# Decode step with mLSTM and sparse attention on one core: the VectorE take-out of a tile's attention output moved from before the weight scaling of a head pair to after it

### Which function is being tuned?

```python
def nsa_core(q, q_rot, t, kv_c, cmp_end, fetch, n_sel, kv_win, s_win, gates):
    s_c = jnp.einsum('bqhgd,bnhd->bqhgn', q, kv_c[:, :, 0]) * scale
    p_c = masked_softmax(s_c, (cmp_end[None, :] <= t[:, None])[None, :, None, None, :])
    o_c = jnp.einsum('bqhgn,bnhd->bqhgd', p_c.astype(q.dtype), kv_c[:, :, 1])
    ...
    s_s = jnp.einsum('bqhgd,bqhsd->bqhgs', q_rot, ks) * scale
    p_s = masked_softmax(s_s, (pos_s <= t[None, :, None, None])[:, :, :, None, :])
    o_s = jnp.einsum('bqhgs,bqhsd->bqhgd', p_s.astype(q.dtype), vs)
    ...
    s_w = jnp.einsum('bqhgd,bshd->bqhgs', q_rot, kv_win[:, :, 0]) * scale
    p_w = masked_softmax(s_w, mask_w[None, :, None, None, :])
    o_w = jnp.einsum('bqhgs,bshd->bqhgd', p_w.astype(q.dtype), kv_win[:, :, 1])
    return gates[..., 0:1] * o_c + gates[..., 1:2] * o_s + gates[..., 2:3] * o_w
...
y = jnp.concatenate([h_m * jax.nn.silu(z_m), o_n * jax.nn.silu(z_n)], axis=-1) @ w_out
```

### What does the change do?

On VectorE, `take_outputs(i - 1)` stood between the maxima and the scaling of pair 8i+2. It now stands at the head of the next step: after that scaling and after `shift_compressed(i + 1)`, and before the maxima of pair 8i+3. Nothing is added or taken out, and the instructions of the other engines stay as they are.

```diff
             for p in range(NT * PAIRS):
                 i = p // PAIRS
+                if p % PAIRS == 2 and i:
+                    take_outputs(i - 1)
                 if p + 1 < NT * PAIRS:
                     for h in range(KVH):
                         max_of(p + 1, h)
-                    if p % PAIRS == 1 and i:
-                        take_outputs(i - 1)
                     for h in range(KVH):
                         scale(p + 1, h)
                 if i + 1 < NT and p % PAIRS == SHIFT:
                     shift_compressed(i + 1)
```

### What did one profiled run look like?

One profiled execution on the slowest core, in us unless ns is written; L12 is line 12 of the kernel. 1 busy time (PEld: TensorE's weight loads), 2 busy tenths in 40 slices (PEclk: granted clock), 3 DMA queues, 4 the chain that ended last, 5 costly groups with the idle time before them and its releaser, 6 DMA issues.

```text
span 1079.0 us, 14564 instructions
## 1 busy us (share of the span) xinstructions
PE 1036.1 (96%) x5353; PEld 620.3 (57%) x5353; DVE 473.4 (44%) x1041; ACT 335.4 (31%) x816; POOL 68.0 (6%) x173
## 2 busy tenths in 40 slices
PE   4999999999999999999999999999999899999997
PEld 3556664444445555578675555666656688445443
DVE  5454333100112222232345888777766466453542
ACT  5421110000001111111104677667766542122121
POOL 1000000000000001112001010100200410000000
PEclk9999999999999999999999999999999999999999
DMA  9402001030402124163101300000020658533512
GB/s 320 180 2 77 1 7 72 0 100 1 81 0 92 28 40 97 35 122 67 55 1 46 106 7 2 1 2 1 2 79 2 155 168 237 176 118 106 168 47 77
DMA packets 83917, 77.49 MB, mean 72 GB/s; under 512 B 29362, under 2 KB 68446, under 8 KB 83782
## 3 DMA queue, kind: packets, MB, share of 16 engines
q1 hardware_dynamic: 72470, 61.84, 19.0%
q10 hardware_dynamic: 11376, 14.72, 5.4%
HBM read 66.59 MB, written 14.10 MB: 75 GB/s over the span
## 4 chain that ended last, share of the span: by engine, by line
PE 86%; DVE 6%; DMA 2%; ACT 2%; issue 2%; SPq 1%; ACTq 0%; DVEq 0%
PE PS L2140 28%; PE PS L2133 14%; PE PS L2382 9%; PE PS L2196 7%; PE PS L2215 6%; PE PS L2228 6%; PE PS L2069 2%; PE PS L2202 1%; DMA WR<-in_w_out 1%; PE PS L2055 1%; PE PS L2411 1%; DMA out_s_C<-GM 1%; SPq L728 1%; PE PS L2138 1%; PE PS L2097 1%
## 5 line engine op out<-in xcount | busy, mean ns | idle before, releaser
L2140 PE MATMUL PS<-WR,XT 128*128 128x512 f32 (+1 forms) x768 | 306.9, 558 | 0.0
L2140 PEld LDWEIGHTS PS<-WR,XT 128*128 128x128 f32 x768 | 144.4, 191 | 147.3 <-issue 144.2
L2133 PE MATMUL PS<-XT,WR 128*128 128x352 f32 x576 | 173.0, 460 | 2.1 <-ACT QN L1046 2.1
L2133 PEld LDWEIGHTS PS<-XT,WR 128*128 128x128 f32 x576 | 108.7, 191 | 61.0 <-ACT QN L1046 2.6
L1616 DVE TENSOR_REDUCE XT<-PS 128x1 f32<-128x640 f32 (+7 forms) x128 | 84.4, 701 | 27.2 <-PE PS L2202 26.7
L2196 PE MATMUL PS<-KTR,XT 64*128 64x512 f32 (+3 forms) x352 | 79.1, 508 | 0.4 <-ACT XT L1176 0.2
L1176 ACT ACTIVATE XT<-PS,XT 128x640 f32<-128x640 f32 (+7 forms) x96 | 66.7, 701 | 9.0 <-DVE XT L1616 8.8
L2215 PE MATMUL PS<-cst,XT 128*128 128x128 f32 x396 | 61.9, 280 | 4.3 <-DVE XT L1627 3.2
L2382 PE MATMUL PS<-WR,KT 128*128 128x512 f32 x128 | 61.0, 599 | 1.6 <-DMA WR<-in_w_out 1.6
L2382 PE MATMUL PS<-WR,QT 128*128 128x512 f32 x128 | 61.2, 599 | 0.0
L1627 DVE TENSOR_SCALAR XT<-XT,small 128x640 f32<-128x640 f32 (+7 forms) x96 | 53.8, 560 | 3.5
(11 more groups left out here) (471 smaller groups left out, 1212.3 us busy)
## 6 DMA issues: line engine op xcount, KB each, us to landing
WR<-in_w_in SPq DMA_DIRECT2D x24, 512.0 KB, 7.7
WR<-in_cache_kv_cmp SPq DMA_DIRECT2D x56, 128.0 KB, 2.5
MT<-row_factors ACTq DMA_DIRECT2D x16, 256.0 KB, 7.0
WR<-in_w_in SPq DMA_DIRECT2D x32, 128.0 KB, 3.3
QN<-in_cache_kv_win SPq DMA_DIRECT2D x8, 512.0 KB, 5.8
out_y_prompt<-MT ACTq DMA_DIRECT2D x8, 512.0 KB, 2.9
out_s_kv_win<-in_cache_kv_win SPq DMA_DIRECT2D x1, 4064.0 KB
XT<-in_x_prompt ACTq DMA_DIRECT2D x6, 512.0 KB, 4.2
```

Of the source, the lines that this page charges most:

```text
L2133: ins = mm(b[:, 0:THIRD], w[:, k, r // 3 * P:(r // 3 + 1) * P], xt[:, k, r % 3 * THIRD:(r % 3 + 1) * THIRD], **f)
L2140: ins = mm(b[:, 0:width], xt[:, k, r * P:(r + 1) * P], w[:, k, :], **f)
```

### How fast was the old version?

| | |
|---|---|
| time, median of 3 runs | 1083.31 us (1080.76 to 1085.6) |
| the profiled execution | 1080.76 us, span 1079.0 us |
| TensorE matmuls (PE) busy | 1036.1 us, 96% |
| VectorE (DVE) busy | 473.4 us, 44% |
| ScalarE (ACT) busy | 335.4 us, 31% |
| chain that ended last | PE 86%, DVE 6%, DMA 2%, ACT 2%, issue 2% |
| attention of the prompt | about 587 to 845 us of the span |

### Did it help?

Slower: a run takes 0.52% more time than it did.

The changed kernel took 1089.18 us (median of 10 runs, 1085.35 to 1092.61), the kernel before 1083.42 us (10 runs, 1080.76 to 1087.48) beside it. The ratio is 1.0052, 95% interval [1.0035, 1.0069]: slower by 5.8 us, or about half a per cent.

A forecast was written before the change was run, and what follows sets the result against it. TensorE was taken to set the pace in the prompt's attention. Boundary stalls of 5.2 us, less a part coming back, left about 4.5 us net (0.4% slower): 1087.6 us predicted, range 1083.6 to 1090.6.

The forecast's parts named there:

- The earlier scaling is worth about 0: Scaling of pair 8i+2: may start up to 0.69 us earlier but waits for the exponentials anyway; gain about 0.
- TensorE stalls at each boundary, the less the later: First product in bank 6: TensorE waits for the take-out behind the shift, about 1.9 us falling to 0; sum 5.2 us.
- Part of it comes back, which leaves 4.5 us: Behind the first boundary: a late TensorE need not make its 0.87 us scaling wait in full; net loss about 4.5 us.
- The later maxima are held by their slack: VectorE, behind the moved take-out: the later maxima move by 0.69 us, which their slack should hold.
- The opposite case, a shift that moves ahead and stalls that are absorbed: Tile boundaries: shift 0.69 us earlier, early stalls absorbed by existing TensorE waits; time near 1083.5 us; no separate chance given.
- A rival reading of the profile: Behind the attention, raised after the measurement: loss is half-clock stretches; take-out ahead of shift would stay near 1088 us; no chance given.

### Why the kernel became slower, and where the prediction stood

**The main cause.** TensorE now waits for the take-out of a tile's outputs before it may write the next tile's first product into bank 6, the PSUM bank that the take-out reads. The take-out stands behind the three VectorE instructions of the shift (`shift_compressed`), and the product can start only 1.43 us after the last of them began; before, TensorE came to it between 0.58 us ahead of that instruction and 1.19 us behind it. The delays add to 5.5 us over six of the seven tile boundaries, and the attention of the prompt grew by 5.88 us, from 256.41 to 262.29 us, while the median grew by 5.8 us. With the take-out put ahead of the shift and still behind the scaling, the attention took 256.25 us and the kernel 1085.31 against 1083.0 us; at an equal clock about 0.8 us of the loss remain by the profile, an estimate, against 5.88 us. With the take-out put behind two more instructions, the kernel took 1106.77 us and TensorE waited at all seven boundaries.

**"The earlier scaling is worth about 0": held.** The prediction gave nothing for the scaling that may start earlier. The scaling waits for the exponentials, not for the take-out: behind the third boundary it began 0.04 us after they were done, in the kernel before and in the changed one. In the kernel with the take-out behind the scaling and ahead of the shift, TensorE came from a tile's first product to the transposes in front of the next one no sooner than before, but 0.01 to 0.17 us later, in all six tiles that ran at full clock in both.

**"TensorE stalls at each boundary, the less the later": held, a little short.** Forecast were 1.9, 1.2, 1.0, 0.6, 0.3, 0.2 and 0 us, 5.2 in sum; read off the trace were 2.01, 1.19, 1.07, 0.59, 0.40, 0.25 and about 0, 5.5 in sum. The missing 0.3 us is 0.05 us at each of six boundaries: the sum did not hold the hand-off from VectorE to TensorE, 0.14 us, and it had the take-out begin 0.69 us behind the start of the shift's last instruction, where it began 0.61 us behind it.

**"Part of it comes back, which leaves 4.5 us": this step missed.** The refund was put at 0.7 us, from a wait of 0.87 us for a scaling behind the first boundary. That wait shrank only to 0.56 us: 0.3 us came back. The reason is that the scaling itself follows work of TensorE. ScalarE waited 2.32 us for late transposes of TensorE before it made the exponentials for which VectorE waited 2.54 us, and the scaling came behind that on VectorE. So a late TensorE moves the scaling too: with the take-out ahead of the shift, the first boundary's product was 0.4 us late, at full clock, and the wait stayed at 0.87 us. In the changed kernel a stretch at half clock lies between the stall and this wait, so whether even 0.3 us would come back at full clock isn't shown.

With the hand-off that makes 5.2 us instead of 4.5. A second term was missing: the two products behind a delay took 1.10 us instead of 1.02 at five boundaries, 0.4 us in all, which makes 5.6 of the 5.88 us by which the attention grew. By difference, the last 0.3 us go to half clock: each of the two profiles has one stretch of 3.4 us of it, in different tiles, and the two need not cost the same. The time given, 1087.6 us, is 0.2 us under 1083.31 plus 4.5. The measured 1089.18 us fell into the range. The best chance had gone to a change within half a per cent, and the ratio of 1.0052 is just past that mark, as the prediction said it would be with a little more loss.

**"The later maxima are held by their slack": nearly.** With an extra VectorE product of 0.68 us that makes the maxima late while bank 6 is free as early as before, no first product in bank 6 waited. One transpose behind the first boundary did, 0.68 us for a scaling, and that tile took 0.6 us longer; the five after it took the same time within 0.2 us. In the changed kernel, where TensorE has stalled for 1.80 us shortly before, this wait does not show.

**The opposite case, a shift that moves ahead and stalls that are absorbed, did not come.** The shift stands behind the scaling, which the exponentials hold, so it did not move ahead by 0.69 us: at the first boundary its last instruction began 0.80 us behind the start of TensorE's transposes in the kernel before and 0.76 us in the changed one, at the third 0.09 us in both; TensorE has little idle time in the attention that could absorb anything (5.4 of 256.41 us, and 0.3 of them came back).

**Clock.** A rival reading of the profile, that the time was lost to TensorE's clock behind the attention, explains 4.6 of the 10.3 us between the two profiles (at 0.96 instead of 0.99) but not the medians: the mean clock of all executions was 0.9912 after and 0.9917 before. The Trainium skill, page "TensorE: Matmul & The Clock Gate", section "The HAM clock gate", says that the engine has two clock levels, 1.2 and 2.4 GHz, and that the number of matmuls which run at the lower one at the start of a kernel varies between runs of the same kernel. The traces agree on the two levels: whole stretches show 0.50 or 1.00. Runs of one kernel differed here as well: 19 runs of the unchanged kernel had a mean clock of 0.988 to 0.995, with times from 1081.41 to 1087.75 us. A straight line through the times and mean clocks of 82 runs, with a level of its own for each kernel (the one before, the changed one, the one with the take-out ahead of the shift, the one with the extra product), gives 0.69 us for each 0.001 of clock. At an equal mean clock, as an estimate, the changed kernel is 5.6 us slower than before (standard error 0.3), the one with the take-out ahead of the shift 0.9 and the one with the extra product 1.1 (0.5 each). The mean times of these two were 1.9 us longer than before. So about 1 us of that is clock, and the rest goes with the 0.8 us and the 0.6 us that their profiles show in the attention. That the clock costs the time, and does not only go with it, is taken from one place where the same work of TensorE took 18.71 us with such a stretch and 17.77 us without.

### What carries over to other kernels?

When an instruction is moved on an engine with slack, look at what waits for its result and what it now stands behind: here 0.69 us of work cost 5.5 us, through the three instructions put in front of it and a consumer on the engine that sets the pace. Read at every place when that consumer comes: here from 0.58 us ahead of the last of those three instructions to 1.19 us behind its start. Add the hand-off between the engines, and count a later wait as given back only if what it waits for does not itself follow the stalled engine. Compare the granted clock of two profiles, stretch by stretch, before taking their difference for the effect of the change.

### What did the runs show of the hardware that was not expected?

A stall of TensorE of about two microseconds can be paid twice. In the kernel with the take-out latest, four of seven stalls of 1.85 to 2.46 us were followed by a stretch of about 3.4 us at half clock, which began between 0.2 us ahead of the stalled product's start and 1.1 us behind it, and the distances between products that held such a stretch grew by 1.6 us more than the stalls alone explain (3.96 and 4.02 us against 2.3 and 2.4). In the changed kernel the stall of 1.80 us at the first boundary was followed by one as well (the two products took 1.79 us instead of 1.02), the smaller four were not. The wait of about 1.2 us for a scaling near 592 us, which every kernel has, was followed by half clock in three of the five profiles: for 3.4 us in the kernel before, for 10.2 us in the kernel with the extra product and in the one with the take-out latest, and not in the changed kernel nor in the one with the take-out ahead of the shift. Length alone did not decide it in these runs.
